# Layout moves of the convolution branch: grouped over channel chunks, on two queues, with gate matmuls placed ahead of and behind the layer-norm sums

### What does this kernel compute?

```python
def layer_norm(x, g, b):
    xf = x.astype(jnp.float32)
    mu = jnp.mean(xf, axis=-1, keepdims=True)
    var = jnp.mean(jnp.square(xf - mu), axis=-1, keepdims=True)
    y = (xf - mu) * lax.rsqrt(var + EPS)
    return y.astype(x.dtype) * g + b

def conformer_conv_branch(glu_in, conv_w, conv_b, ln_a_g, ln_a_b, w_a_out, b_a_out):
    a, g = jnp.split(glu_in, 2, axis=-1)
    a = a * jax.nn.sigmoid(g)                       # (B, S, 1024)
    a = lax.conv_general_dilated(                   # depthwise, causal, width 31
        a, conv_w[:, None, :], window_strides=(1,), padding=[(CONV_K - 1, 0)],
        dimension_numbers=('NWC', 'WIO', 'NWC'), feature_group_count=W_CONV) + conv_b
    a = jax.nn.silu(layer_norm(a, ln_a_g, ln_a_b))
    return a @ w_a_out + b_a_out                    # (B, S, 2048)

# in reference(), the middle one of three sub-layers
        n = modulate(rms_norm(h, g_mix), ada[:, 1, 0], ada[:, 1, 1])
        proj = n @ w_in                             # 2048 -> 7168 columns
        glu_in = proj[..., :2 * W_CONV]
        pool_in = proj[..., 2 * W_CONV:2 * W_CONV + W_POOL]
        gate_a = jax.nn.sigmoid(proj[..., 2 * W_CONV + W_POOL:2 * W_CONV + W_POOL + D_MODEL])
        gate_b = jax.nn.sigmoid(proj[..., 2 * W_CONV + W_POOL + D_MODEL:])
        y_a = conformer_conv_branch(glu_in, conv_w, conv_b, ln_a_g, ln_a_b, w_a_out, b_a_out)
        y_b = pool_branch(pool_in, w_b_group, b_b_group, ls_b)
        mix = (gate_a * y_a + gate_b * y_b) @ w_out
        h = h + ada[:, 1, 2][:, None, :] * mix
```

### Which lines change?

`to_phase` and `from_phase` take a range of chunks: one move carries 32 partitions of one phase of all chunks of the range. The first three chunks go into the phase layout together, the others one by one as before. The way back goes in two halves of four chunks, the first by 16 moves on SyncE's queue, the second by 8 moves on SyncE's and 8 on GpSimd's queue; it was 128 moves on SyncE's. The first pooling steps are P0 P1 C0 in place of P0 C0 P1. The last pooling projection and the gate projections of the first two output chunks change places: one gate group (16 matmuls) now stands ahead of the layer-norm sums, seven behind it, then the pooling chunk 7. Five of the eight sigmoids wait until after the layer norm on ScalarE, and the pooling sums of chunk 6 until after it on VectorE. The weights of all these are loaded ahead.

```diff
--- before.py
+++ after.py
@@ -197,6 +197,7 @@
         for i in range(8):
             dma_sems[("xi", i)] = sem("sem_xi%d" % i)
             dma_sems[("zo", i)] = sem("sem_zo%d" % i)
+            dma_sems[("zp", i)] = sem("sem_zp%d" % i)
 
         S = Sched()
 
@@ -569,19 +570,24 @@
             S.add("pool", lambda e: e.dma_start(out=Bcw.ap3[:, 0, :], in_=cwp, max_dma_last_dim=8192),
                   writes=[Bcw.r(0)], dma="cw")
 
-            def to_phase(c):
+            x4v = Bx4.ap3.rearrange("p (c j) u -> p c j u", j=NPH)
+            z4v = Bz4.ap3.rearrange("p (c j) u -> p c j u", j=NPH)
+
+            def to_phase(c0, c1):
                 for j in range(NPH):
                     for p in range(NPH):
-                        S.add("sp", lambda e, o=Bx4.ap3[p * CHB:(p + 1) * CHB, NPH * c + j, :],
-                              i=Babf.ap3[j * CHB:(j + 1) * CHB, c, p * PHW:(p + 1) * PHW]: e.dma_start(out=o, in_=i),
-                              reads=[Babf.r(c)], writes=[Bx4.rr(NPH * c, NPH * c + NPH)], dma=("xi", c))
-
-            def from_phase(c):
-                for j in range(NPH):
+                        S.add("sp", lambda e, o=x4v[p * CHB:(p + 1) * CHB, c0:c1, j, :],
+                              i=Babf.ap3[j * CHB:(j + 1) * CHB, c0:c1, p * PHW:(p + 1) * PHW]: e.dma_start(out=o, in_=i),
+                              reads=[Babf.rr(c0, c1)], writes=[Bx4.rr(NPH * c0, NPH * c1)], dma=("xi", c0))
+
+            def from_phase(c0, c1, js, eng):
+                for j in js:
                     for q in range(NPH):
-                        S.add("sp", lambda e, o=Bz.ap3[j * CHB:(j + 1) * CHB, c, q * OWN:(q + 1) * OWN],
-                              i=Bz4.ap3[q * CHB:(q + 1) * CHB, NPH * c + j, :]: e.dma_start(out=o, in_=i),
-                              reads=[Bz4.rr(NPH * c, NPH * c + NPH)], writes=[Bz.r(c)], dma=("zo", c))
+                        S.add(eng, lambda e, o=Bz.ap3[j * CHB:(j + 1) * CHB, c0:c1, q * OWN:(q + 1) * OWN],
+                              i=z4v[q * CHB:(q + 1) * CHB, c0:c1, j, :]: e.dma_start(out=o, in_=i),
+                              reads=[Bz4.rr(NPH * c0, NPH * c1)],
+                              writes=[Bz.r(c, 256 * js[0], 256 * js[-1] + 256) for c in range(c0, c1)],
+                              dma=("zo" if eng == "sp" else "zp", c0))
 
             def glu_evict(c, bks, blks):
                 for (ba, bg), (x, y) in zip(bks, blks):
@@ -597,8 +603,8 @@
                     for (a, b, o) in segments(x, y):
                         op_tt(Babf.ap3[:, c, o:o + b - a], psum[ba][:, a - x:b - x], tmp[:, ti, a - x:b - x], ALU.mult,
                               [psr(ba), Btmp.r(ti, a - x, b - x)], [Babf.r(c, o, o + b - a)])
-                    if y == T:
-                        to_phase(c)
+                    if y == T and c >= 2:
+                        to_phase(0 if c == 2 else c, c + 1)
 
             def build_w(c):
                 for blk in range(NPH * c, NPH * c + NPH):
@@ -640,10 +646,11 @@
                         op_tt(acc_q, acc_q, Bsq.ap3[:, pr % 2, :], ALU.add,
                               [Brs.r(0, 512, 1024), Bsq.r(pr % 2)], [Brs.r(0, 512, 1024)])
 
-            def pool_mm(c, hook=None):
-                sl = fill_kc(w_in[16 + c])
+            def pool_mm(c, sl=None):
+                if sl is None:
+                    sl = fill_kc(w_in[16 + c])
                 vp = slot_view(sl, KC, P)
-                for i, (x, y) in enumerate(TB4):
+                for (x, y) in TB4:
                     bk = new_bank()
                     mm_group(bk, vp, lambda kc: nT[:, kc, x:y], lambda kc: Bn.r(kc, x, y), y - x, KALL, sl)
                     if x == 0:
@@ -651,8 +658,6 @@
                                [psr(bk), HM_R], [Bv.r(0, p * PHW, p * PHW + HPH) for p in range(NPH)], scale=HM_AP)
                     for (a, b, o) in segments(x, y):
                         op_act(Bv.ap3[:, 0, o:o + b - a], psum[bk][:, a - x:b - x], AF.Copy, [psr(bk)], [Bv.r(0, o, o + b - a)])
-                    if i == 1 and hook is not None:
-                        hook()
 
             def pool_dve(c):
                 g = c // 2
@@ -706,16 +711,16 @@
                     op_act(Bz4.ap3[:, blk, :], By.ap3[:, blk, :], AF.Silu,
                            [By.r(blk), Bpp.r(0, C_LG + blk, C_LG + blk + 1), Bpp.r(0, C_LB + blk, C_LB + blk + 1)], [Bz4.r(blk)],
                            bias=pp[:, C_LB + blk:C_LB + blk + 1], scale=pp[:, C_LG + blk:C_LG + blk + 1])
-                from_phase(c)
 
             split_head(w_in, 8, glu_evict, TB3[0:2], TB3[2:3], 3, ffn1_late_norm)
-            for step in "P0 C0 P1 C1 G3 C2 P2 G4 C3 P3 G5 C4 P4 G6 C5 G7 C6 P5 P6 C7".split():
+            for step in "P0 P1 C0 G3 C1 P2 G4 C2 P3 G5 C3 G6 C4 P4 G7 C5 P5 C6 P6 C7".split():
                 c = int(step[1])
                 if step[0] == "P":
                     if c == 0:
                         build_w(0)
                     pool_mm(c)
-                    pool_dve(c)
+                    if c < 6:
+                        pool_dve(c)
                 elif step[0] == "G":
                     sa = fill_kc(w_in[c])
                     sg = fill_kc(w_in[8 + c])
@@ -725,16 +730,15 @@
                     if c < 7:
                         build_w(c + 1)
 
-            pool_mm(7, ln_stats)
-            for c in range(8):
-                ln_apply(c)
-            pool_dve(7)
-
-            def gate_mm(col, hi, sl, sig_ap, sig_r):
+            def gate_only(hi, sl):
                 a, b = halves[hi]
                 x, y = HALO + a, HALO + b
                 bk = new_bank()
                 mm_group(bk, slot_view(sl, KC, P), lambda kc: nT[:, kc, x:y], lambda kc: Bn.r(kc, x, y), 512, KALL, sl)
+                return bk
+
+            def gate_mm(hi, sl, sig_ap, sig_r):
+                bk = gate_only(hi, sl)
                 op_act(sig_ap, psum[bk][:, :], AF.Sigmoid, [psr(bk)], [sig_r])
 
             def sig_place(d, k, hi):
@@ -745,27 +749,62 @@
                     return tmp[:, hi, :], Btmp.r(hi)
                 return tmp[:, k, :], Btmp.r(k)
 
+            sl_p = {}
             for d in range(2):
                 for k in range(2):
-                    sl = fill_kc(w_in[24 + 16 * k + d])
-                    for hi in range(2):
-                        gate_mm(k, hi, sl, *sig_place(d, k, hi))
+                    sl_p[(d, k)] = fill_kc(w_in[24 + 16 * k + d])
+            sl_pool = fill_kc(w_in[16 + 7])
+
+            def ab_fill(d):
+                return fill_slot([(w_a_out[d], 8, P, 0), (w_b[d], 2, P, 1024)])
+
+            abs_ = [ab_fill(0), ab_fill(1)]
+            sigs = []
+
+            def gate_p(d, k, hi):
+                bk = gate_only(hi, sl_p[(d, k)])
+                ap, rg = sig_place(d, k, hi)
+                sigs.append(lambda: op_act(ap, psum[bk][:, :], AF.Sigmoid, [psr(bk)], [rg]))
+
+            gate_p(0, 0, 0)
+            sigs.pop(0)()
+            ln_stats()
+            gate_p(0, 0, 1)
+            gate_p(0, 1, 0)
+            sigs.pop(0)()
+            sigs.pop(0)()
+            gate_p(0, 1, 1)
+            for k in range(2):
+                for hi in range(2):
+                    gate_p(1, k, hi)
+            for c in range(4):
+                ln_apply(c)
+            from_phase(0, 4, range(NPH), "sp")
+            for c in range(4, 8):
+                ln_apply(c)
+            from_phase(4, 8, (0, 1), "sp")
+            from_phase(4, 8, (2, 3), "pool")
+            pool_dve(6)
+            for f in sigs:
+                f()
+            pool_mm(7, sl_pool)
+            pool_dve(7)
             for d in range(KC):
                 g = d // 4
                 if d >= 2:
                     sl_g = [fill_kc(w_in[24 + d]), fill_kc(w_in[40 + d])]
-                sl_ab = fill_slot([(w_a_out[d], 8, P, 0), (w_b[d], 2, P, 1024)])
+                sl_ab = abs_[d] if d < 2 else ab_fill(d)
                 vao = slot_view(sl_ab, 8, P, 0)
                 vbo = slot_view(sl_ab, 2, P, 1024)
                 for hi, (a, b) in enumerate(halves):
                     (ga, ga_r), (gb, gb_r) = sig_place(d, 0, hi), sig_place(d, 1, hi)
                     if d >= 2:
-                        gate_mm(0, hi, sl_g[0], ga, ga_r)
-                        gate_mm(1, hi, sl_g[1], gb, gb_r)
+                        gate_mm(hi, sl_g[0], ga, ga_r)
+                        gate_mm(hi, sl_g[1], gb, gb_r)
                     bya = new_bank()
                     byb = new_bank()
                     mm_group(byb, vbo, lambda kc: Bmx.ap3[:, 2 * g + kc, a:b], lambda kc: Bmx.r(2 * g + kc, a, b), 512, [0, 1], sl_ab)
-                    mm_group(bya, vao, lambda kc: Bz.ap3[:, kc, a:b], lambda kc: Bz.r(kc, a, b), 512, list(range(8)), sl_ab)
+                    mm_group(bya, vao, lambda kc: Bz.ap3[:, kc, a:b], lambda kc: Bz.r(kc), 512, list(range(8)), sl_ab)
                     op_stt(tmp[:, 3, :], psum[byb][:, :], pp[:, C_BB + d:C_BB + d + 1], gb, ALU.add, ALU.mult,
```

### Where does the old version spend its time?

The page is one execution under the profiler, slowest core; times in us unless marked ns, Lnnn a source line. Parts: engine busy times, 40 slices in busy tenths (PEclk is TensorE's granted clock), DMA queues, the critical chain, the costliest instruction groups (busy, mean ns, idle before and its releaser), DMA issues.

```text
span 2742.9 us, 37634 instructions; the slowest of 8 cores (2724.0 to 2742.9 us)
## 1 busy us (share of the span) xinstructions
PE 2547.7 (93%) x14754; PEld 1417.4 (52%) x14754; DVE 937.8 (34%) x1308; ACT 401.6 (15%) x710; POOL 289.6 (11%) x544
## 2 busy tenths in 40 slices
PE   1489999999999999899649999999999999999997
PEld 1256666666666666577314444444444444444445
DVE  4234345443454326465512223451112111121126
ACT  3210000000000114322401111250000000000013
POOL 1111111111111100000001110000000000000002
PEclk8589999999999999999768999999999999999999
DMA  9999999899998955634344446354444444444435
GB/s 230 170 162 149 146 156 156 132 147 146 160 154 131 146 105 126 125 63 69 56 114 79 82 82 108 54 87 82 76 76 75 76 76 76 77 77 75 69 64 158
DMA packets 102268, 301.37 MB, mean 110 GB/s; under 512 B 13904, under 2 KB 28368, under 8 KB 101968
## 3 DMA queue, kind: packets, MB, share of 16 engines
q0 software_dynamic: 75888, 259.59, 58.7%
q1 hardware_dynamic: 26208, 39.38, 4.5%
HBM read 537.44 MB, written 16.78 MB: 202 GB/s over the span
## 4 chain that ended last, share of the span: by engine, by line
PE 85%; DMA 5%; SPq 3%; DVE 2%; ACT 2%; issue 2%; POOL 0%; DVEq 0%; ACTq 0%; POOLq 0%
PE ps L260 85%; DMA ring<-w_ada 4%; SPq L583 3%; ACT nT L270 1%; DVE U L274 1%; DMA hT<-xT 1%; DMA hT<-U 1%; DVE hT L285 0%; DVE rs L291 0%; SPq L576 0%; ACT L270 0%; ACT rs L270 0%; POOL ring L307 0%; DVE hT L274 0%; ACT tmp L270 0%
## 5 line engine op out<-in xcount | busy, mean ns | idle before, releaser
L260 PE MATMUL ps<-nT,ring 128*128 128x352 bf16 (+2 forms) x9344 | 1678.6, 342 | 14.9 <-ACT nT L270 10.2
L260 PEld LDWEIGHTS ps<-nT,ring 128*128 128x128 bf16 x9344 | 920.0, 99 | 758.0 <-issue 75.4
L260 PE MATMUL ps<-U,ring 128*128 128x352 bf16 (+3 forms) x4480 | 806.0, 341 | 53.8 <-DMA U<-hT 53.8
L260 PEld LDWEIGHTS ps<-U,ring 128*128 128x128 bf16 x4480 | 437.8, 98 | 411.4 <-issue 69.4
L270 ACT ACTIVATE tmp<-ps 128x352 f32<-128x352 f32 (+1 forms) x302 | 158.8, 528 | 1914.7 <-PE ps L260 1914.5
L274 DVE TENSOR_TENSOR U<-tmp,ps 128x352 bf16<-128x352 f32 (+1 forms) x220 | 128.7, 586 | 907.6 <-PE ps L260 894.6
L285 DVE SCALAR_TENSOR_TENSOR hT<-ps,ghT,hT 128x352 f32<-128x352 f32 (+3 forms) x288 | 182.8, 635 | 363.6 <-PE ps L260 363.6
L375 DVE SCALAR_TENSOR_TENSOR ring<-ring,rs 128x2048 bf16<-128x2048 bf16 x112 | 252.9, 2284 | 1.0 <-DMA ring<-w_adaD 1.0
L307 POOL DMA_DIRECT2D ring<-w_in x232 | 122.8, 532 | 1057.0 <-PE ps L260 1022.2
L307 POOL DMA_DIRECT2D ring<-w_out x118 | 62.4, 529 | 588.0 <-PE ps L260 575.5
L307 POOL DMA_DIRECT2D ring<-w_adaD x112 | 59.3, 530 | 544.3 <-PE ps L260 489.4
(11 more groups left out here) (53 smaller groups left out, 393.4 us busy)
## 6 DMA issues: line engine op xcount, KB each, us to landing
ring<-w_in POOLq DMA_DIRECT2D x232, 512.0 KB, 7.1
ring<-w_adaD POOLq DMA_DIRECT2D x112, 512.0 KB, 8.0
ring<-w_out POOLq DMA_DIRECT2D x80, 512.0 KB, 6.7
ring<-w_ada POOLq DMA_DIRECT2D x32, 512.0 KB, 23.4
ring<-w_out POOLq DMA_DIRECT2D x38, 384.0 KB, 5.8
hT<-xT SPq DMA_DIRECT2D x4, 2112.0 KB, 20.9
hscr<-hT SPq DMA_DIRECT2D x16, 512.0 KB, 9.0
hT<-hscr SPq DMA_DIRECT2D x16, 512.0 KB, 9.5
```

Of the source, the lines that this page charges most:

```text
L260: e.matmul(o, l, r, start=st, stop=sp, skip_group_check=sk),
```

### How long did it take before?

| | us |
|---|---|
| median of 3 runs | 2732.63 (2732.41 to 2847.48) |
| the profiled execution: time, and span of its slowest core | 2744.75, 2742.9 |
| spans of the 8 cores | 2724.0 to 2742.9 |
| TensorE busy, of the span | 2547.7 (93%) |
| VectorE, ScalarE, GpSimd busy | 937.8, 401.6, 289.6 |

### Did it help?

The edit saved 2.2% of the run time.

The kernel after the change takes 2671.67 us (median of 4 runs, 2669.42 to 2674.19) against 2732.52 us before: 60.85 us less, a ratio of 0.9778 with a 95% interval of 0.9759 to 0.9797. The whole interval lies past 2%, its upper end (2.03% less) only just. Executions in which one die's cores ran at a lower clock and took some per cent longer are left out of the ratios and of the times of the experiments.

The account below looks back on a forecast made before the run. TensorE bounds the kernel, losing time to layout moves: 69.0 us of reachable waits less 8 gives 61 us, plus 7 us from the clock makes 68; 2732.6 - 68 = 2665 us, range 2650 to 2695 us.

Parts of the forecast that it names:

- An issue costs the same for a move four times as large: Return moves on SyncE: 0.7 us to issue each grouped move, taken from a 512 KB reload's 0.69 us.
- the way to the other side: Return: issue cost grows to about 2.5 us, TensorE still waits some 40 us, kernel 2712 us; chance within 2%: 0.24.
- 5 us of the return's wait stay: Return after the layer norm: 32 moves replace 128, leaving 5 us of TensorE's 53.8 us wait.
- The gate group fills the wait for the layer-norm sums: At the layer-norm sums: a gate group fills TensorE's 4.6 us wait.
- 7 us come back through the clock: Behind the stall: granted clock 0.77 for 40 us, worth 9 us, of which 7 us are taken back.
- 3 us of the wait before the first convolution stay: Before the first convolution: three chunks' moves needed at once, only 16 issues; 3 of 10.6 us of waiting stay.

### Why was the prediction right, and where a term was off?

The main cause of the gain is that the layer norm's result returns to the channel layout by 32 moves where it took 128. Before, one queue issued them at 82.56 / 128 = 0.65 us each, TensorE had run out of other work 61 us before the last was issued (1347.4 against 1408.5 us), and it stood still for 58.7 us in all (core 0). After the change that wait is 3.1 us. With the grouped return alone put into the kernel before, the time fell from 2732.5 to 2680.66 and 2683.57 us; with the whole change but the return left at 128 moves on one queue it was 2725.49 us, and with those 128 moves split over two queues 2695.08 us. The last run has the same moves and bytes as the one ahead of it, so that issuing, and not transferring, was the limit. The time forecast was 2665 us with a range of 2650 to 2695; 2671.67 us came, a gain of 60.85 us where 68 were forecast.

- **An issue costs the same for a move four times as large: right.** The forecast took 0.7 us from a reload of 512 KB. The 24 grouped moves on SyncE's queue took 16.46 / 24 = 0.69 us each on core 0, and 32 of them 23.32 / 32 = 0.73 us when all were on SyncE. This also decides against the way to the other side, an issue of 2.5 us with 40 us of waiting and the kernel at 2712 us. (The terms of the forecast give 2707 us for such a wait, or 2714 us if the gain before the first convolution is lost too.)
- **5 us of the return's wait stay: about right.** It was 2.4 to 3.1 us on the eight cores. TensorE's work behind the sums lasted 31.5 us, not 38, since the clock was full; the last move landed 37 us behind the sums, where 38 were forecast. The wait that it replaces was read from a core whose TensorE arrived late: 53.8 us there, 57.5 to 59.3 us on the six cores that had full clock ahead of the stall. This term was too small by 7 us (55.6 gained, 48.8 forecast).
- **The gate group fills the wait for the layer-norm sums: right,** 4.6 to 0.4 us. With the grouped return alone and the old order it stayed at 4.6 us, with the new order and 128 moves it was 0.3 us.
- **7 us come back through the clock: wrong, and the step that failed.** The forecast saw a granted clock of 0.77 in the 40 us behind the stall and took the loss away from the median time. But that clock belonged to two cores of one die, in an execution 12 us longer than the median. On both the clock stood at 0.81 to 0.85 for 30 us before the stall began, and the slowest core reached the statistics of the next layer's norm at 1772.0 us, core 0 at 1758.2. The other six cores had the same stall and full clock from 1420 us on, and so had all eight cores with the new order and 128 moves within 10 us behind a stall of 58 to 60 us: a long stall alone does not bring the low clock. What held it down on the two cores is open. On core 0 the clock was 0.85 for 10 us behind the stall, which is 1.5 us to get back by estimate. It was also 0.66 from 1310 to 1320 us, around the wait for the sums, and 1.00 there after the change; but after the change it is 0.66 from 1340 to 1350 us, around the 3.1 us that are still waited. All that core 0 gained beyond its waits is 62.7 - 60.9 = 1.8 us, for all of these together.
- **3 us of the wait before the first convolution stay: wrong.** 4.9 to 8.4 us stayed on the eight cores (8.0 on core 0, against 9.8 before), where 9.1 to 10.7 us had been waited, so this term brought 1.7 to 5.2 us by the core, 3.2 in the mean, where 7.6 were forecast. Issuing was as forecast, 16 moves; but they landed slowly.

The DMA issues of core 0 between 1125 and 1161 us, first before and then after the change (tensors, queue, count, size, median us from issue to landing; ahead of them, of the change, the queues with packets, MB and share of the 16 engines):

```profile
ring<-w_in POOLq DMA_DIRECT2D x7, 512.0 KB, 9.6
hT<-U SPq DMA_DIRECT2D x44, 16.5 KB, 6.5
```

```profile
q0 software_dynamic: 1152, 4.19, 74.8%
q1 hardware_dynamic: 1792, 0.81, 9.5%
...
ring<-w_in POOLq DMA_DIRECT2D x8, 512.0 KB, 10.3
hT<-U SPq DMA_DIRECT2D x16, 49.5 KB, 9.9
```

A grouped move took 9.9 us to land here and 2.1 us in the return at 1325 to 1341 us. In this stretch eight weight loads are under way (4.19 MB, 74.8% of the DMA engines); in the return there are nearly none. That the weight loads are the cause is read from the traces: no run moved them away from these moves. The same was seen in the return, though, with moves of one size: when it went by 128 moves over two queues, SyncE's moves landed in 1.9 us before the weight loads began and in 7.2 us beside them.

The forecast time came close partly by luck. On core 0 it missed 7 us of gain in the return; it took 5 us too much for the clock, 6 us too much for the first convolution, and did not foresee 0.7 us of new waits for weights (up to 3.4 us on other cores, none on two). These waits are there because the loads for the third output chunk now stand on GpSimd's queue behind the moves that wait for the layer norm. With all 32 moves on SyncE those waits are gone, the return's wait is 8.7 us, and the time is the same within what can be measured (2672.95 us): the second queue mattered for 128 moves (30 us) and not for 32.

### What carries over to other kernels?

When a queue issues many small moves back to back and the DMA engines are idle (here a DMA share of 0.15 during the stall), count moves times issue time against the work that covers them; grouping along a free dimension divides the stall, a second queue halves it, and once the moves are grouped the second queue adds little. What stands behind the moves on the second queue starts at another time, here the weight loads, and can collide with the moves still to come on the first. Before a clock loss is booked as a gain, look whether other cores of the same execution show it, and whether the profiled execution was longer than the median from which it is subtracted.

### What did the runs show of the hardware that had not been expected?

- A move between two places of SBUF landed much later when weight loads were beside it. Moves of 16 KB took 1.9 us at a quiet time and 7.2 us beside loads of 512 KB, in one execution and on one core. The grouped moves took 2.1 us in the return (64 KB) and 9.9 us beside eight such loads (49.5 KB).
- Waits of a few microseconds already show in the granted clock. Core 0 of the kernel after waited 3.1 us at 1342 us and has a granted clock of 0.66 in the 10 us from 1340 to 1350 us, with full clock on either side; around the 8.0 us wait that ends near 1160 us it has 0.66 from 1155 to 1165 us.
- Cores 4 and 5 of the kernel before had a granted clock of 0.81 to 0.85, between the two levels, from 1320 to 1350 us and of 0.81 from 1420 to 1480 us, with TensorE busy throughout, while the other two cores of their die had 1.00. Between 1100 and 1560 us no core of the other five profiled executions shows such a stretch longer than 10 us. What brings it is open.
- SyncE needs 0.65 us to issue a move of 16 KB in 32 rows of 512 bytes, 0.67 to 0.73 us for one of 64 KB in 128 rows. GpSimd needs 0.49 to 0.55 us for either. The Trainium skill, "DMA: Bandwidth & Descriptors", section "Issuing engines are not separate DMA queues", calls the sequencer's time to initiate a DMA usually small relative to the DMA itself. Here it was not small: 1.8 us from issue to landing with 0.65 us of issuing each, so that the transfers overlapped and the issuing added up, to 82 us.
